# A decoder trunk on eight cores: last gate product and final norm rearranged, three weight units in plain fp32

## What was changed

- One more unit of the last down product (`down1` unit 9 of 0 to 10) and the two left units of the last gate become plain fp32.
- ScalarE and VectorE split only the two right gate units in this stage. The third gate unit's high part stands behind the last block's taps, silu and the table load for the sigmoid; its low part stands on VectorE before the first residual add after the down product. The fourth's stand at their old places. The copy, taps and silu of the last block have no gate or down split between them.
- The right half of the gate is multiplied as two pieces of 256 columns, each with its own bank. Sigmoid, product, residual and gain follow in three pieces (512, 256, 256).
- The second transposes of the normed residual stand inside the first gate unit; the matmuls of `keep_warm` ahead of the gate are gone; VectorE's `x_low` of the first half stands ahead of the second residual add.
- The final norm's sum of squares is taken in three pieces (two on ScalarE, the last on VectorE), its root on ScalarE after a table load, the reciprocal on VectorE. The output is scaled and stored in 640 columns (VectorE, SyncE's queue) and 384 (ScalarE, its own queue).

Left out of the diff: the first layer's `sigmoids` and `gated` lose their `layer` argument and keep their work; new semaphores; `last_gated`, which is the old `gated` without the sum of halves, on a piece.

```diff
 NATIVE |= {FIRST["wo"] + 2, FIRST["wo"] + 3, FIRST["pool"]} | {FIRST[f"up{layer}.0"] + half for layer in range(2) for half in range(2)}
-NATIVE |= {FIRST[f"down0.{BLOCKS - 2}"], FIRST[f"down0.{BLOCKS - 1}"], FIRST[f"down1.{BLOCKS - 1}"]}
+NATIVE |= {FIRST[f"down0.{BLOCKS - 2}"], FIRST[f"down0.{BLOCKS - 1}"], FIRST[f"down1.{BLOCKS - 2}"], FIRST[f"down1.{BLOCKS - 1}"]}
+NATIVE |= {FIRST["gate1"], FIRST["gate1"] + 1}
 SPLIT = [n for n in range(N_UNITS) if n not in NATIVE]
...
+        ss_final, rms = small[0:OWN, 12:15], small[0:OWN, 155:156]
+        FINAL_SS = 2 * NORM["final"]
+        Y_AT = (slice(0, 640), slice(640, D))
...
+        GATE1_AT = (slice(0, HALF), slice(HALF, HALF + 256), slice(HALF + 256, D))
+        GATE1_BANK = (0, 1, 3)
...
-            for c in range(2):
-                sp.wait_ge((y_by_dve, y_by_act)[c], 1)
-                sp.dma_start(out[:, HALVES[c]], half_sum[:, HALVES[c]]).then_inc(out_done, 16)
+            sp.wait_ge(y_by_dve, 1)
+            sp.dma_start(out[:, Y_AT[0]], half_sum[:, Y_AT[0]]).then_inc(out_done, 16)
...
-            pool.memset(g_whole[:, 0, :, OWN:2 * OWN], 0.0).then_inc(gpad_done, 1)
+            pool.memset(g_whole[:, :, :, OWN:2 * OWN], 0.0).then_inc(gpad_done, 1)
...
-            inverse("final")
...
-                    elif i == BLOCKS - 1:
-                        splits(FIRST["proj1"] if layer == 0 else FIRST[f"down{layer}.{BLOCKS - 2}"], 0)
-                    elif i:
-                        splits(FIRST[f"gate{layer}"], 0)
+                    elif i == BLOCKS - 1 and layer == 0:
+                        splits(FIRST["proj1"], 0)
+                    elif i and layer == 0:
+                        splits(FIRST["gate0"], 0)
...
-                splits(FIRST[f"gate{layer}"] + 1, 0)
-
...
-                    if layer:
-                        src = half_sum[:, HALVES[c]]
-                        act.activation(src, bank[c][OWN:2 * OWN, :], ACT.Copy).then_inc(half_out, 1)
-                        if c:
-                            squares("final", 0)
-                        act.wait_ge(arg_done, c + 1)
...
+            def final_squares(piece):
+                act.wait_ge(h_done, 2 * H["ple1"] + piece + 1)
+                act.activation(junk[0:OWN, GATE1_AT[piece]], h_own[:, GATE1_AT[piece]], ACT.Square, scale=D ** -0.5,
+                               accum_out=ss_final[:, piece:piece + 1]).then_inc(ss_done, 1)
+            def last_sigmoids():
+                j = NORM["ple1"]
+                scale = inv[0:OWN, j:j + 1]
+                act.wait_ge(unit_done, FIRST["gate1"] + 2)
+                act.wait_ge(inv_done, j + 1)
+                act.activation(gate_of(0), bank[0][0:OWN, :], ACT.Sigmoid, scale=scale).then_inc(gate_done, 1)
+                for piece in range(1, 3):
+                    src = half_sum[:, GATE1_AT[piece]]
+                    act.wait_ge(gate1_mm, piece)
+                    act.activation(src, bank[GATE1_BANK[piece]][OWN:2 * OWN, 0:256], ACT.Copy).then_inc(half_out, 1)
+                    if piece == 2:
+                        final_squares(1)
+                    act.wait_ge(arg_done, piece)
+                    act.activation(gate_of(piece), src, ACT.Sigmoid, scale=scale).then_inc(gate_done, 1)
+                    if piece == 1:
+                        final_squares(0)
+                table_for(ACT.Sqrt)
+                act.wait_ge(rms_part, 2)
+                act.wait_ge(ss_last, 1)
+                act.activation(rms, ss_final[:, 2:3], ACT.Sqrt, bias=ss[0:OWN, 6:7]).then_inc(rms_done, 1)
...
-            sigmoids(1)
-
+            last_sigmoids()
             act.wait_ge(inv_done, NORM["final"] + 1)
-            act.wait_ge(gained, 2)
-            act.activation(half_sum[:, HALVES[1]], rows_sb[0:OWN, 2, HALVES[1]], ACT.Copy,
+            act.wait_ge(gained, 3)
+            act.activation(half_sum[:, Y_AT[1]], rows_sb[0:OWN, 2, Y_AT[1]], ACT.Copy,
                            scale=inv[0:OWN, NORM["final"]:NORM["final"] + 1]).then_inc(y_by_act, 1)
+            act.wait_ge(y_by_act, 1)
+            act.dma_start(out[:, Y_AT[1]], half_sum[:, Y_AT[1]]).then_inc(out_done, 16)
...
-                    elif i == BLOCKS - 1:
-                        splits(FIRST["proj1"] if layer == 0 else FIRST[f"down{layer}.{BLOCKS - 2}"], 0)
-                splits(FIRST[f"gate{layer}"], 0)
+                    elif i == BLOCKS - 1 and layer == 0:
+                        splits(FIRST["proj1"], 0)
+                splits(FIRST["gate0"] if layer == 0 else FIRST["gate1"] + 2, 0)
...
-                if layer:
-                    dve.wait_ge(half_out, c + 1)
-                    dve.tensor_tensor(half_sum[:, at], half_sum[:, at], bank[c][0:OWN, :], ALU.add).then_inc(arg_done, 1)
...
+            def argument(piece):
+                at = GATE1_AT[piece]
+                dve.wait_ge(half_out, piece)
+                dve.tensor_tensor(half_sum[:, at], half_sum[:, at], bank[GATE1_BANK[piece]][0:OWN, 0:256], ALU.add).then_inc(arg_done, 1)
+            def last_gated(piece):
+                at = GATE1_AT[piece]
+                dve.wait_ge(gate_done, 2 + piece + 1)
+                dve.tensor_tensor(gate_of(piece), gate_of(piece), emb[1][:, at], ALU.mult).then_inc(gated_done, 1)
+                dve.wait_ge(gated_done, 2 + piece + 1)
+                dve.tensor_tensor(h_own[:, at], h_own[:, at], gate_of(piece), ALU.add).then_inc(h_done, 1)
+            def last_gained(piece):
+                at = GATE1_AT[piece]
+                dve.wait_ge(h_done, 2 * H["ple1"] + piece + 1)
+                dve.tensor_tensor(rows_sb[0:OWN, 2, at], rows_sb[0:OWN, 2, at], h_own[:, at], ALU.mult).then_inc(gained, 1)
...
+                if layer:
+                    x_low(name, 0)
                 down_end(layer, 1)
-                x_low(name, 0)
+                if layer == 0:
+                    x_low(name, 0)
...
             ffn_end(1)
+            splits(FIRST["gate1"] + 3, 0)
             dve.wait_ge(late_in, 32)
-            for c in range(2):
-                gated(1, c)
-            for c in range(2):
-                dve.wait_ge(h_done, 2 * H["ple1"] + c + 1)
-                dve.tensor_tensor(rows_sb[0:OWN, 2, HALVES[c]], rows_sb[0:OWN, 2, HALVES[c]], h_own[:, HALVES[c]], ALU.mult).then_inc(gained, 1)
-
+            last_gated(0)
+            argument(1)
+            last_gained(0)
+            last_gated(1)
+            argument(2)
+            last_gained(1)
+            dve.wait_ge(ss_done, FINAL_SS + 1)
+            dve.tensor_scalar(ss[0:OWN, 6:7], ss_final[:, 0:1], EPS, None, ALU.add).then_inc(rms_part, 1)
+            dve.wait_ge(ss_done, FINAL_SS + 2)
+            dve.wait_ge(rms_part, 1)
+            dve.tensor_tensor(ss[0:OWN, 6:7], ss[0:OWN, 6:7], ss_final[:, 1:2], ALU.add).then_inc(rms_part, 1)
+            last_gated(2)
+            dve.wait_ge(h_done, 2 * H["ple1"] + 3)
+            dve.tensor_tensor_reduce(out=q_sb[0:OWN, GATE1_AT[2]], in0=h_own[:, GATE1_AT[2]], in1=h_own[:, GATE1_AT[2]], scale=1.0 / D, scalar=0.0,
+                                     op0=ALU.mult, op1=ALU.add, accum_out=ss_final[:, 2:3]).then_inc(ss_last, 1)
+            last_gained(2)
+            dve.wait_ge(rms_done, 1)
+            dve.reciprocal(inv[0:OWN, 6:7], rms).then_inc(inv_done, 1)
             dve.wait_ge(inv_done, NORM["final"] + 1)
-            dve.wait_ge(gained, 1)
-            dve.tensor_scalar(half_sum[:, HALVES[0]], rows_sb[0:OWN, 2, HALVES[0]], inv[0:OWN, NORM["final"]:NORM["final"] + 1],
+            dve.wait_ge(gained, 3)
+            dve.tensor_scalar(half_sum[:, Y_AT[0]], rows_sb[0:OWN, 2, Y_AT[0]], inv[0:OWN, NORM["final"]:NORM["final"] + 1],
                               None, ALU.mult).then_inc(y_by_dve, 1)
         @block.tensor
...
             turn_residual("ffn1", 0)
             keep_warm(7, 6)
             ffn(1)
-            keep_warm(2, 6)
-            rows_product("ple1", FIRST["gate1"], (0, 1), COLUMNS_FIRST, {1: lambda: turn_residual("ple1", 1)})
+            gate1 = FIRST["gate1"]
+            for half in range(2):
+                pe.wait_ge(*ready(gate1 + half))
+                pe.wait_ge(x32_done, 2 * XS["ple1"] + half + 1)
+                unit_product(gate1 + half, bank[0][0:OWN, :], OWN, half, {} if half else {2: lambda: turn_residual("ple1", 1)}).then_inc(unit_done, 1)
+            for piece in range(1, 3):
+                at, dst = GATE1_AT[piece], GATE1_BANK[piece]
+                for half in range(2):
+                    unit = gate1 + 2 + half
+                    pe.wait_ge(*ready(unit))
+                    pe.wait_ge(xlo_done, 2 * HALVED["ple1"] + half + 1)
+                    for kk in range(KH):
+                        k = half * KH + kk
+                        for i, (x_at, part) in enumerate(passes(OWN)):
+                            last = pe.matmul(bank[dst][:, 0:256], xs[:, k, x_at],
+                                             part(unit)[:, kk * 512 + at.start - HALF:kk * 512 + at.stop - HALF],
```

(62 more changed lines are left out.)

## The computation

```python
def rmsnorm(x, g):
    inv = lax.rsqrt(jnp.mean(x * x, axis=-1, keepdims=True) + RMS_EPS)
    return (x * inv) * g

for i in range(2):
    h = h + mix                       # attention (i = 0) or causal pooling (i = 1) of rmsnorm(h)
    u = conv3(rmsnorm(h, ffn_norm_g[i]) @ w_up[i]) + conv_b[i]      # three taps along the tokens
    left, right = jnp.split(u, 2, axis=-1)
    h = h + (jax.nn.silu(left) * right) @ w_down[i]
    gate = jax.nn.sigmoid(rmsnorm(h, ple_norm_g[i]) @ w_ple_gate[i])
    h = h + gate * (p[i] @ w_ple_proj[i])
out = rmsnorm(h, final_norm_g)
```

## Where the time went without the edit

| | before |
|---|---|
| time, median of 2 runs | 433.52 us (410.71 and 456.33) |
| profiled execution: time; span of the slowest core (core 2) | 408.41 us; 406.8 us |
| spans of the 8 cores | 402.5 to 406.8 us |
| TensorE busy | 374.3 us (92%) |
| VectorE, ScalarE, GpSimd busy | 296.9, 259.6, 35.9 us |
| chain that ended last | PE 48%, DVE 18%, issue 12%, ACT 11% |

### One profiled run, no edit

The page is one execution under the profiler, slowest core; times in us unless marked ns, Lnnn a source line. Parts: engine busy times, 40 slices in busy tenths (PEclk is TensorE's granted clock), DMA queues, the critical chain, the costliest instruction groups (busy, mean ns, idle before and its releaser), DMA issues.

```text
span 406.8 us, 5877 instructions; the slowest of 8 cores (402.5 to 406.8 us)
## 1 busy us (share of the span) xinstructions
PE 374.3 (92%) x1734; PEld 245.7 (60%) x1734; DVE 296.9 (73%) x474; ACT 259.6 (64%) x394; POOL 35.9 (9%) x55
## 2 busy tenths in 40 slices
PE   0999899999999999999999999999999999998670
PEld 0888767777789744656656664646346565554450
DVE  2573996486776764699998999713688889798483
ACT  4567963425436752789779876564387877877343
POOL 0066100000001102010000001000600000000001
PEclk9999999999999999999999999977999999999986
DMA  6999986220220699999999999999989999992001
GB/s 178 339 292 349 329 313 192 105 103 2 104 97 7 238 306 331 289 363 337 347 337 350 346 345 338 339 317 338 321 282 312 334 353 342 347 346 106 0 0 27
DMA packets 16358, 102.73 MB, mean 253 GB/s; under 512 B 2094, under 2 KB 2434, under 8 KB 4486
## 3 DMA queue, kind: packets, MB, share of 16 engines
q1 hardware_dynamic: 16104, 101.21, 73.8%
q0 software_dynamic: 224, 1.16, 1.1%
HBM read 101.84 MB, written 0.26 MB: 251 GB/s over the span
## 4 chain that ended last, share of the span: by engine, by line
PE 48%; DVE 18%; issue 12%; ACT 11%; POOL 4%; DMA 2%; SPq 2%; DVEq 1%; ACTq 0%; POOLq 0%
PE bank L1046 19%; PE bank L1043 9%; DVE w_lo L718 9%; PE bank L1301 4%; ACT w_hi L471 3%; DMA w_raw<-weights 2%; PE bank L1297 2%; ACT e L574 2%; POOL acc L403 2%; PE bank L1200 1%; DVE k L851 1%; PE bank L1202 1%; PE bank L1201 1%; PE bank L1363 1%; SPq L365 1%
## 5 line engine op out<-in xcount | busy, mean ns | idle before, releaser
L718 DVE TENSOR_TENSOR w_lo<-w_raw,w_hi 128x2048 fp32r<-128x2048 f32 x72 | 163.3, 2285 | 17.5 <-ACT w_hi L471 17.5
L471 ACT ACTIVATE w_hi<-w_raw 128x2048 fp32r<-128x2048 f32 x72 | 137.2, 1908 | 4.2 <-PE bank L1046 2.4
L1046 PE MATMUL bank<-w_hi,xs 128*84 128x512 f32 (+2 forms) x344 | 119.0, 404 | 6.9 <-DVE w_lo L718 4.0
L1046 PEld LDWEIGHTS bank<-w_hi,xs 128*84 128x84 f32 (+2 forms) x344 | 51.7, 150 | 34.6 <-issue 8.7
L1046 PE MATMUL bank<-w_lo,xs 128*84 128x512 f32 (+2 forms) x180 | 71.8, 399 | 0.0
L1043 PE MATMUL bank<-w_raw,x 128*66 128x512 f32 (+1 forms) x120 | 53.8, 592 | 0.0
L1301 PE MATMUL bank<-w_hi,gs 128*84 128x512 f32 (+1 forms) x112 | 43.7, 427 | 1.4 <-DVE w_lo L718 1.4
L1046 PEld LDWEIGHTS bank<-w_lo,xs 128*84 128x84 f32 (+2 forms) x180 | 27.7, 154 | 13.5 <-issue 1.1
L1043 PEld LDWEIGHTS bank<-w_raw,x 128*66 128x66 f32 (+1 forms) x120 | 16.9, 144 | 28.3 <-issue 26.5
L640 ACT ACTIVATE u_sb<-bank,small 84x512 f32<-84x512 f32 (+1 forms) x22 | 15.1, 685 | 26.8 <-PE bank L1043 12.0
L626 ACT ACTIVATE conv<-bank,cols 128x82 f32<-128x82 f32 (+1 forms) x88 | 28.7, 405 | 3.0 <-PE bank L1280 3.0
(11 more groups left out here) (154 smaller groups left out, 557.6 us busy)
## 6 DMA issues: line engine op xcount, KB each, us to landing
w_raw<-weights SPq DMA_DIRECT2D x92, 1024.0 KB, 15.1
x_raw<-xT SPq DMA_DIRECT2D x8, 256.0 KB, 7.2
w_raw<-weights SPq DMA_DIRECT2D x4, 256.0 KB, 6.5
rows_sb<-rows POOLq DMA_DIRECT2D x1, 792.0 KB, 12.8
h<-x_own SPq DMA_DIRECT2D x1, 336.0 KB
x<-xqT SPq DMA_DIRECT2D x1, 336.0 KB, 17.5
h<-h POOLq DMA_DIRECT2D x1, 256.0 KB, 7.3
out<-emb SPq DMA_DIRECT2D x2, 128.0 KB, 2.3
```

What stands on the lines that cost most here:

```text
L471: act.activation(high(m)[:, :], raw(m)[:, :], ACT.Copy).then_inc(hi_done, 1)
L718: dve.tensor_tensor(low(m)[:, :], raw(m)[:, :], high(m)[:, :].bitcast(F32), ALU.subtract).then_inc(lo_done, 1)
L1046: last = pe.matmul(dst, xs[:, k, x_at], part(unit)[:, kk * 512:(kk + 1) * 512], start=k == 0 and i == 0, stop=k == KT - 1 and i == len(way ...
```

## A guess before measuring

In each core's last 45 us no engine is full: TensorE waits for low parts VectorE makes from ScalarE's high parts. Gate 3.6 us and tail 1.5 us, about 5 us off 408 to 410, gave 404.5 us, range 400 to 410.5.

## Measured

Run time went down by 0.87%.

The changed kernel takes 407.14 us (median of 14 runs, 405.28 to 423.14), the kernel before 410.71 us (median of 13). The ratio is 0.9913 with a 95% interval of 0.9884 to 0.9942: 3.6 us less, under 1%. The 433.52 us given for the kernel before come from two executions, of which one was disturbed; the interval leaves such executions out.

What follows compares the result with a forecast made beforehand.

Steps and rivals of the forecast that it cites:

- The first residual add: After the second layer's down product: 1.2 us sooner by the plain unit alone, 1.4 us later with VectorE's low part ahead.
- The gate: Last gate product: ends near 393 us against 396.7 us, no low part awaited in its left half; gain 3.6 us.
- the two right pieces: Right half of the gate: low parts ready, 3.7 us at the full clock, to some 393 us.
- the strongest way to a slower time: Two plain gate units: clock falls to half as filler is gone and TensorE idles; 7 us more, ending at 411 us.
- The tail: Last matmul to last scaling's end: 6.7 us becomes about 5.2 by narrower piece, early left half, root on ScalarE; gain 1.5.
- The new table load for the root: Final norm on ScalarE: the load is hidden; counted within the tail's gain of 1.5 us, no size of its own.
- The sum: Whole run: 5 us off some 408 to 410 us, 1.2%, giving 404.5 us.

## Review

### Why the prediction was right, and which of its terms was mis-sized

**What made the kernel faster.** The time fell by 3.6 us (410.71 to 407.14 us, ratio 0.9913, interval 0.9884 to 0.9942), because the last gate product no longer asks for the low parts of its left half (a low part is what VectorE makes of a weight unit, or of the activations, by subtracting the high part that ScalarE has copied). Before, TensorE waited twice for one of them, 1.15 us and 4.02 us; in the changed kernel it stands idle nowhere from the first transposes of the gate's input to the last matmul. Left units in plain fp32 take TensorE longer (eight matmuls of about 0.45 us for a unit, where a split unit has eight of 0.23), but nothing holds them. Counted from the end of the last up product, the first residual add came 1.4 us later, the stretch from it to the last matmul became 2.8 us shorter (19.9 to 17.1 us), so that the last matmul came 1.4 us sooner, and the part behind it became 1.9 us shorter. Even that second gain leans on the plain units: with the new tail alone, and the gate split as before, the part behind the last matmul shrank by only 0.6 to 1.0 us: when TensorE was done, VectorE was still at the left half and had both right pieces to sum.

**What held the gain down.** The change puts VectorE's low part of the third gate unit ahead of the first residual add after the down product. With that one operation moved behind the adds, the kernel's end came 4.0 us sooner still (ratio to the kernel before 0.9818, interval 0.9755 to 0.988). So the change as made gives less than half of what its parts give in a better order.

**Step by step.**

- The first residual add was forecast 1.4 us later than before, because the low part in front of it has to wait for silu, a table load and a high part on ScalarE. It came 1.37 us later (10.34 against 8.97 us), behind just these operations. Without that low part it was to come 1.2 us sooner than before; with the low part moved behind the adds it came 1.08 us sooner (7.89 us). Right.
- The gate was forecast to end 3.6 us sooner, and ended 1.4 us sooner. This is the term that was mis-sized. The forecast ran the transposes and the rest of the down product at the full clock; in fact TensorE had been idle for 2.46 us behind the late add, the granted clock was 0.57 and 0.58 in the next two stretches of 2 us, and the four matmuls of the rest took 3.40 us. With nine filler matmuls in the idle time, whose sums are not used, and the add as late as ever, the same four took 1.98 us and the last matmul ended 1.6 us sooner, so 1.6 of the missing 2.2 us are the clock. Most of the others are the two right pieces, which took 4.0 us where 3.5 to 3.7 were put.
- The Trainium skill's page "TensorE: Matmul & The Clock Gate", in its Part 1, describes a clock gate that grants the array 1.2 GHz when it has been idle and 2.4 GHz when it has been busy, by how busy it was recently. The trace agrees: the granted clock fell to 0.57 behind the idle stretch of 2.46 us and stayed at 1.00 when the stretch was filled.
- The prediction named the clock as the strongest way to a slower time, at half for the two plain gate units because the filler ahead of the gate is gone and TensorE idles behind VectorE's add: 7 us more, ending at 411 us (404.5 and 7 make 411.5). The clock did fall behind that idle time, but on the work ahead of the plain units: when they began it was back, and they took 7.5 us with the transposes between them, as forecast. The price was 1.6 us. That it stopped there was not forecast and does not always hold: on one core of the changed kernel with the root on GpSimd, the low clock took in half of the first plain unit (3.03 us instead of 1.93 for four matmuls) and the last matmul ended 1.5 us later than on the others.
- The tail, from the last matmul to the last scaling's end, was forecast 1.5 us shorter and became 1.9 us shorter. The size was near, but the three reasons given were not weighed against one another. The root's move from GpSimd to ScalarE is worth 0.42 us (1.20 us from sum to scaling with GpSimd, 0.78 with ScalarE). With the whole new tail behind a left half split as before, 0.6 to 1.0 us were gained, so 0.9 to 1.3 us hang on the left half being done early. That leaves 0.2 to 0.6 us for the narrower last piece, an estimate by subtraction.
- The new table load for the root was called hidden, and it was. In the trace it stands from 398.49 to 399.77 us, beside VectorE's last product, add and sum of squares, and ScalarE waits for that sum until 400.17 us. The Trainium skill's page "ScalarE: Activation LUTs", section "What ACT_TABLE_LOAD costs", puts a change of table at about 1283 ns for the load and about 1380 ns for a drain. The trace agrees with the load (1.28 us) and shows no drain: the operation before ended at 398.47 us, the one behind began at 399.78 us. The measurement decides; by that page's figures, an estimate, load and drain would have ended near 401.1 us and not been hidden.
- The sum was 5 us and the measured difference 3.6 us; 404.5 us was forecast, 407.14 us came, inside the range of 400 to 410.5 us and within 2%. The 2.2 us that the gate missed were made up in part by luck, as the tail and the stores gave 0.4 and 0.2 us more than was put for them. The other part of the way from 404.5 to 407.14 us is the start: the forecast began near 409.5 us, and the kernel before took 410.71. The range also took in times of the kernel before, which begin at 409.02 us, so a time inside it says little for the steps.

**What stays open.** No run has the plain left units alone, so how the gain up to the last matmul divides between them, the plain down unit and the new order of the small operations around them is not shown. Whether split left units, with several low parts and high parts moved at once, could end as early as the plain ones was not tried; one such move, with the second unit's low part made earlier in the kernel before, ended TensorE's wait of 4.02 us, brought two others of 1.72 and 1.68 us, and won 1.0 us.

### What to carry to other kernels

When work is taken off one engine's list, look at what moves up in its order: an operation that is needed late, put ahead of one that TensorE waits for, cost 4.0 us here, more than the change won. A unit that needs no preparation can be the better choice over one that is twice as fast to multiply (0.45 and 0.23 us a matmul here), where the preparation is what the stage waits for. And a gain in the last steps after TensorE has to be read together with what was already done when TensorE ended.

### What was not expected of the hardware

An idle stretch of 2.46 us after dense work was followed by about 4 us in which the granted clock was near 0.57, while 1.10 us of idle time behind nine filler matmuls left it at 1.00, and so did three idle stretches of 1.68 to 1.78 us in the kernel before with one low part made earlier. How long the clock stayed low differed behind the same idle time: on one core of the changed kernel with the root on GpSimd it was 0.62, 0.50, 0.50 and 0.68 in the four stretches of 2 us from 375 us on, and that core's last matmul ended 1.5 us later than the others'.

The kernel before shows the same drop behind its wait of 4.02 us (0.70 from 389 to 391 us, 0.50 from 391 to 393). The 24 matmuls behind that wait took 7.38 us. Eight of the same kind ahead of it took 2.10 us and the last ones follow one another every 0.23 us, so at the full clock the 24 would have taken about 5.8 us, an estimate. So both kernels lost about 1.6 us to the clock in this stage, at different places.
